# Nine transposes in one block, the state product a chunk later, own outputs behind the third chunk, and one multiply on another engine

## The chip, the cores and the metric

One Trainium2 chip with eight NeuronCores. Every core runs the same program on its own share of the tokens; the cores don't exchange data. The metric is the device time of the slowest core in microseconds (us). A core has TensorE (PE: products into PSUM), VectorE (DVE), ScalarE (ACT), GpSimd (POOL) and SyncE (SP, which issues the transfers here). Each engine runs its own instructions in program order and waits on semaphores for the others.

## The reference

One layer of a streaming encoder over 16 learned meta tokens and 1024 tokens of width 1024, all float32:

```
h = concat(meta, x)
m = mixer(rmsnorm(h, pre_g));  out = (h + rmsnorm(m, post_g))[16:]
mixer: proj = h @ w_in, split into
  A: y_a = a_b * conv3(a_c * a_x) * silu(a_z)                        width 512
  B: silu(causal conv4(x, B, C)) -> chunked state-space scan, 16 heads of 64, 2 groups,
     state 128; y_b = rmsnorm(y * silu(b_z))                         width 1024
  C: layernorm(conv31(c_a * sigmoid(c_g))) -> silu * silu(c_z)       width 512
  out = concat(y_a, y_b, y_c) @ w_out
scan: y = (own-token part: C.B weighted by decays, times x*dt) + C * state + d_skip * x
```

## The kernel before

Each core owns 128 tokens, and computes the scan's state at their start from all 912 tokens ahead of them (zero rows where there are none), in eight tiles of 114 (PT, NPT), by one weighted sum, with no exchange between cores. So branch B's projections (B, x) run over 1040 tokens (L), the rest over 128 own tokens plus a halo.

Products are made in about float32 accuracy from split operands: ScalarE writes w_hi (a rounded copy in fp32r, L437), VectorE writes w_lo = w_raw - w_hi (L1086), and TensorE adds three fp32r products (L707 to L709 in long chunks, L771 to L773 in units, L1033 to L1035 in the output). `split_until(t)` on ScalarE and VectorE makes these halves up to weight tile t; weight tiles come through eight slots, and a tile's transfer starts when the tile eight places ahead of it is used up. Halo tiles (cm, cg, ca, ac, ax) use plain float32 products (L757) with h_own, the normalised inputs of the 158 last tokens, and need no halves.

The order of work is written out by hand for each engine. Start: chunks of the input are split into h_hi (L446, ScalarE) and h_lo (L1094, VectorE), squared (L454) and summed (L1105); TensorE makes their statistics (L789), ScalarE and VectorE root and reciprocal (L1118), and TensorE spreads the factors over partitions (L798), which ScalarE copies to rbc (L468). h_own is one multiply of GpSimd (L376).

Then a loop over n = 1 to 7. Iteration n runs on TensorE: chunk 0 of x tile n, transposes, chunk 1, transposes, half of the state products, chunk 2, the last transposes and the other half; then GROUP[n], four halo tiles or four units (eight at n = 7), and own_y of the tile before in the middle. The scan work of iteration n belongs to x tile n - 1 (head pair n - 1), whose convolution was done in iteration n - 1: VectorE evacuates the chunks (L1130, scaled by rbc), ScalarE makes the first tap (L513), VectorE three more (L1145), ScalarE Silu (L518). `turn` (L913) transposes the 1040 tokens of the tile in nine parts, four and four and one, into one PSUM bank (bT); `expand` (L1333) of VectorE scales each four into xdd; `scale_own` (L585) of ScalarE takes the ninth; `add_state` (L927) sums 8 products into bank bS; `state_copy` (L594) copies it; `own_y` (L945, L946) makes the own outputs and the state's part in bank bY, and `finish_y` (L1342 to L1346) of VectorE adds them. Between these VectorE does the 31 taps of the conformer convolution (L1372, `conf_some`) until iteration 5, then the product of two gates (L1505, ga_ready), whose transposes (L780, turn_gate) TensorE makes in iteration 6; c_mean and c_var are the sums of the layernorm there. `head_b`, `gate_b` and `rest_b` scale, gate and split branch B's outputs, and `out_tile` multiplies them with w_out.

Of the kernel before, what the change touches and what calls it, by code (L numbers as in the profile page):

```python
# [86 lines left out]
def hybrid_mixer_kernel(nc, x_chunks, x_own, w_tiles, w_dt, params, post_g, out):  # L87
# [106 lines left out]

    def prm_col(name, j=0, n=1):
        return prm[:, PRM[name][0] + j:PRM[name][0] + j + n]
# [155 lines left out]
    def _(eng):  # L352
# [19 lines left out]
        eng.wait_ge(prm_in, 16)  # L372
        for h in range(2):
            eng.wait_ge(x_half_in[2, h], 16)
        a = PREFIX - (KC - 1) - CH[2][0]
        eng.tensor_tensor(h_own[:], x_in[2][:, :, a:a + HW], prm_col("pre_g", 0, KD).unsqueeze(2).broadcast_to([P, KD, HW]),  # L376
                          ALU.mult).then_inc(h_own_ready, 1)

# [46 lines left out]
    def _(eng):  # L425
# [22 lines left out]
        def squares(c):  # L448

            eng.wait_ge(h_ready, KD * (c + 1))  # L450
            eng.wait_ge(dtc_done, c + 1)
            if c == 2:
                eng.wait_ge(h_own_ready, 1)
            act(x_in[c][:], x_in[c][:], ACT.Square).then_inc(sq_done, 1)  # L454

# [39 lines left out]
        squares(1)  # L495
        keep_rbc(0)
        squares(2)
# [80 lines left out]
        def scale_own(n):  # L578
# [4 lines left out]
            for h in range(2):  # L583
                cols = slice(HD * h, HD * (h + 1))
                ins = act(xd[n % 2][:, h, cols], ps[:, bT, cols], ACT.Copy, scale=dt[:, NPT, 2 * n + h:2 * n + h + 1])  # L585
# [33 lines left out]
        for n in range(1, N_B):  # L619
# [5 lines left out]
            split_until(x + 2)  # L625
            if n == 1:
                exps(1)
# [16 lines left out]
            if n == 6:  # L644
                eng.wait_ge(cvar_done, 1)
                act(rstd[:], ps[:, bY, 0:P], ACT.Sqrt, bias=prm_col("ln_eps")).then_inc(csd_done, 1)
            first_tap(2 + n, 1, xr[n % 2], xs[n % 2])
            scale_own(n - 1)
            state_copy(n - 1)
# [46 lines left out]
    def _(eng):  # L696
# [153 lines left out]
        eng.wait_ge(h_own_ready, 1)  # L850
# [50 lines left out]
        def turn(n, r):  # L901

            if r == 0:
                eng.wait_ge(silu_done, 3 + n)
            if n == 0 and r == 0:
                eng.wait_ge(cb_ready, 1)
            if r:
                eng.wait_ge(expanded, 2 * n + r)
            elif n:
                eng.wait_ge(own_scaled, n)  # L910
            for i in range(4 if r < 2 else 1):
                a, w = TOK_TILES[4 * r + i]
                last = eng.transpose(ps[0:w, bT, P * i:P * (i + 1)], xs[n % 2][:, a:a + w], ident[:])  # L913
            last.then_inc(turned, 1)

        def add_state(n, half):

            eng.wait_ge(expanded, 2 * n + half + 1)
            if half == 0:
                if n:  # L920

                    eng.wait_ge(state_copied, n)
                else:
                    eng.wait_ge(ea_exp, 3)
                    eng.wait_ge(b_copied, 4)
            for m in range(4 * half, 4 * half + 4):
                last = mm(ps[:, bS, 0:P], b_tok[0:PT, n // 4, m, :], xdd[0:PT, m, :], start=(m == 0), stop=(m == NPT - 1))  # L927
            if half:
                last.then_inc(state_done, 1)

        def own_y(n):
# [9 lines left out]
            if n == N_B - 3:  # L941

                eng.wait_ge(csd_done, 1)
            for h in range(2):
                mm(ps[:, bY, 0:P], xd[n % 2][:, h, :], e_all[:, 2 * n + h, :], start=(h == 0), stop=(h == 1))  # L945
            mm(ps[:, bY, P:2 * P], state[:], c_own[:, n // 4, :], start=True, stop=True).then_inc(y_done, 1)  # L946

        def c_mean():

            eng.wait_ge(csum_done, 2)  # L950
            eng.wait_ge(y_read, N_B - 3)
            mm(ps[:, bY, 0:P], ones_c[:], csum[:, 0, :], start=True, stop=True).then_inc(cmean_done, 1)
# [681 lines left out]
```

## Time and profile before

| | us |
|---|---|
| median of 3 runs | 264.55 (264.35 to 266.47) |
| profiled execution, its own time | 265.32 |
| its span, slowest core (core 2) | 263.6 |
| spans of the eight cores | 261.3 to 263.6 |
| granted TensorE clock, mean of a core | 0.993 to 0.997 |
| TensorE, VectorE, ScalarE, GpSimd busy | 252.5, 219.8, 139.2, 18.8 |

The span goes from the first to the last instruction of a core; the execution's own time holds 1.7 us more around it. Busy time of TensorE is the time in which at least one product is under way; products overlap, so spacings of starts say more than durations. Times below are in us from the span's start unless marked ns.

### The profile page before, as it was taken

How to read it: one execution, taken by the hardware profiler on the slowest of the kernel's cores; microseconds unless marked ns; L12 is line 12 of the kernel's file. 1: busy time of each engine (PE TensorE's matmuls, PEld its weight loads, DVE VectorE, ACT ScalarE, POOL GpSimd, SP SyncE). 2: the span in 40 equal slices, each digit the busy share in tenths (PEclk: the TensorE clock that was granted, in tenths of full speed). 3: DMA queues.
4: the chain of work that ended last, by engine and by line, in shares of the span. 5: the costliest groups of instructions: out<-in, count | busy, mean ns of one | idle time of the engine just before them, and what ended most of it. 6: DMA issues, size and time to landing. Idle time of an engine off the chain costs nothing.

```text
span 263.6 us, 4404 instructions; the slowest of 8 cores (261.3 to 263.6 us)
## 1 busy us (share of the span) xinstructions
PE 252.5 (96%) x1689; PEld 236.4 (90%) x1689; DVE 219.8 (83%) x440; ACT 139.2 (53%) x215; POOL 18.8 (7%) x28
## 2 busy tenths in 40 slices
PE   7899799999999999999999999999999999999991
PEld 7779589999999999999999989999998998788880
DVE  1769993998899967898598899979998659999973
ACT  2869743763697540401214345145286386789843
POOL 3003000000000000000000000000420000012503
PEclk9999999999999999999999999999999999999998
DMA  6999624304510471164067039028118307999922
GB/s 142 293 320 336 227 85 126 116 0 159 185 57 0 160 191 52 62 182 156 0 178 224 0 91 302 7 82 261 57 57 191 154 4 223 295 290 319 294 95 80
DMA packets 11652, 39.87 MB, mean 151 GB/s; under 512 B 1264, under 2 KB 2032, under 8 KB 11632
## 3 DMA queue, kind: packets, MB, share of 16 engines
q1 hardware_dynamic: 11488, 39.54, 48.9%
q8 instruction: 13, 0.21, 0.3%
q10 hardware_dynamic: 144, 0.07, 0.2%
q14 instruction: 7, 0.06, 0.1%
HBM read 39.07 MB, written 0.52 MB: 150 GB/s over the span
## 4 chain that ended last, share of the span: by engine, by line
PE 76%; DMA 8%; DVE 8%; ACT 4%; SPq 2%; issue 1%; DVEq 0%
PE ps L709 12%; PE ps L707 12%; PE ps L708 12%; PE ps L757 11%; PE ps L927 5%; DMA x_in<-x_chunk 5%; DMA w_raw<-w_tiles 4%; PE ps L771 4%; PE ps L772 4%; PE ps L773 4%; PE ps L913 3%; DVE h_lo L1094 2%; PE ps L1033 1%; PE ps L945 1%; DVE w_lo L1086 1%; PE ps L1035 1%
## 5 line engine op out<-in xcount | busy, mean ns | idle before, releaser
L707 PE MATMUL ps<-h_hi,w_hi 128*128 128x346 f32 (+3 forms) x224 | 75.2, 336 | 0.1
L709 PE MATMUL ps<-h_hi,w_lo 128*128 128x346 f32 (+3 forms) x224 | 72.9, 325 | 0.0
L708 PE MATMUL ps<-h_lo,w_hi 128*128 128x346 f32 (+3 forms) x224 | 72.7, 325 | 0.0
L1086 DVE TENSOR_TENSOR w_lo<-w_raw,w_hi 128x1024 fp32r<-128x1024 f32 x42 | 51.1, 1238 | 5.5 <-ACT w_hi L437 5.5
L707 PEld LDWEIGHTS ps<-h_hi,w_hi 128*128 128x128 f32 x224 | 42.2, 188 | 1.6 <-DVE h_lo L1094 1.1
L437 ACT ACTIVATE w_hi<-w_raw 128x1024 fp32r<-128x1024 f32 x42 | 42.0, 1047 | 2.8 <-DMA w_raw<-w_tiles 2.7
L708 PEld LDWEIGHTS ps<-h_lo,w_hi 128*128 128x128 f32 x224 | 42.2, 188 | 0.3
L709 PEld LDWEIGHTS ps<-h_hi,w_lo 128*128 128x128 f32 x224 | 42.1, 188 | 0.4
L513 ACT ACTIVATE xs<-xr,prm 128x694 f32<-128x694 f32 (+1 forms) x16 | 13.1, 821 | 52.8 <-DVE xr L1130 52.8
L757 PE MATMUL ps<-h_own,w_raw 128*128 128x130 f32 (+2 forms) x288 | 37.4, 285 | 0.0
L757 PEld LDWEIGHTS ps<-h_own,w_raw 128*128 128x128 f32 x288 | 35.8, 190 | 0.0
L1372 DVE SCALAR_TENSOR_TENSOR y_c<-u,prm,y_c 128x128 f32<-128x128 f32 x120 | 32.8, 346 | 0.0
L1145 DVE SCALAR_TENSOR_TENSOR xs<-xr,prm,xs 128x1040 f32<-128x1040 f32 x24 | 31.1, 1297 | 1.3 <-ACT xs L513 1.1
L1130 DVE TENSOR_TENSOR xr<-ps,rbc 128x346 f32<-128x346 f32 (+4 forms) x30 | 15.1, 515 | 13.7 <-PE ps L709 11.4
L518 ACT ACTIVATE xs<-xs 128x1040 f32<-128x1040 f32 x8 | 8.6, 1074 | 26.4 <-DVE xs L1145 26.4
L927 PE MATMUL ps<-xdd,b_tok 114*128 114x128 f32 x128 | 16.7, 275 | 0.0
L771 PE MATMUL ps<-w_hi,h_hi 128*128 128x512 f32 x40 | 16.4, 409 | 0.0
L1094 DVE SCALAR_TENSOR_TENSOR h_lo<-x_in,prm,h_hi 128x228 fp32r<-128x228 f32 (+2 forms) x24 | 14.4, 659 | 2.3 <-ACT h_hi L446 2.3
L927 PEld LDWEIGHTS ps<-xdd,b_tok 114*128 114x128 f32 x128 | 15.5, 191 | 0.3
L772 PE MATMUL ps<-w_lo,h_hi 128*128 128x512 f32 x40 | 15.8, 394 | 0.0
L773 PE MATMUL ps<-w_hi,h_lo 128*128 128x512 f32 x40 | 15.7, 393 | 0.0
L446 ACT ACTIVATE h_hi<-x_in,prm 128x228 fp32r<-128x228 f32 (+2 forms) x24 | 12.1, 574 | 3.0 <-DMA x_in<-x_chunk 2.8
(187 smaller groups left out, 363.3 us busy)
## 6 DMA issues: line engine op xcount, KB each, us to landing
w_raw<-w_tiles SPq DMA_DIRECT2D x61, 512.0 KB, 4.9
x_in<-x_chunk SPq DMA_DIRECT2D x2, 940.0 KB, 15.1
x_in<-x_chunk SPq DMA_DIRECT2D x2, 684.0 KB, 11.2
more_raw<-w_tiles SPq DMA_DIRECT2D x2, 512.0 KB, 8.1
x_in<-x_chunk SPq DMA_DIRECT2D x4, 228.0 KB, 7.1
w_raw<-w_tiles SPq DMA_DIRECT2D x2, 256.0 KB, 8.0
pg<-post_g SPq DMA_DIRECT2D x1, 512.0 KB, 10.1
x_tm<-x_own SPq DMA_DIRECT2D x1, 512.0 KB, 10.9
```

The lines of the kernel that those rows point to most:

```text
L437: act(halves("hi", s), halves("raw", s), ACT.Copy).then_inc(whi_done, 1)
L707: mm(dst, hi, h_hi[:, k, a:a + w], start=(k == 0), stop=False)
L708: mm(dst, hi, h_lo[:, k, a:a + w], start=False, stop=False)
L709: last = mm(dst, lo, h_hi[:, k, a:a + w], start=False, stop=(k == KD - 1))
L757: last = mm(ps[:, short_bank(tile), 0:w], w_raw[:, slot(t), k * P:(k + 1) * P], h_own[:, k, HW - w:HW], start=(k == 0), stop=(k == KD - 1))
L771: mm(dst, h_hi[:, k, PREFIX:L], hi, start=(k == 0), stop=False)
L772: mm(dst, h_hi[:, k, PREFIX:L], lo, start=False, stop=False)
L773: last = mm(dst, h_lo[:, k, PREFIX:L], hi, start=False, stop=(k == KD - 1))
L927: last = mm(ps[:, bS, 0:P], b_tok[0:PT, n // 4, m, :], xdd[0:PT, m, :], start=(m == 0), stop=(m == NPT - 1))
L1086: eng.tensor_tensor(halves("lo", s), halves("raw", s), halves("hi", s).bitcast(F32), ALU.subtract).then_inc(wlo_dve, 1)
L1145: ins = eng.scalar_tensor_tensor(dst[:], xr[b][:, k:k + L], w[:, k:k + 1], dst[:], ALU.mult, ALU.add)
L1372: ins = eng.scalar_tensor_tensor(y_c[:, i, :], src, w[:, k:k + 1], y_c[:, i, :], ALU.mult, ALU.add)
```

## The change

Six things, in all of the scan iterations from n = 2 on (iteration 1 keeps its order):

- `turn` makes all nine transposes in one block behind chunk 0, into three PSUM banks (bT, bS, and the end of bY) in place of one. It waits for the Silu, and for the last readers of those banks, all of the tile before.
- `add_state` makes all its eight products (sixteen records) behind chunk 1; both `expand` of VectorE run together behind the evacuation of chunk 0.
- `own_y` runs directly behind chunk 2, and `finish_y` directly behind that chunk's evacuation, ahead of the next split and the taps.
- ScalarE runs `scale_own` behind the first split and `state_copy` behind the first tap; one split moves ahead of the first tap.
- In iteration 6 the gate transposes (ga_t) stand behind the block of nine, c_mean behind the state products, c_var behind the second unit. Around the output, tile 7's transposes run as one block behind the gate transposes z0_t, its state products behind output tile 0, its own_y ahead of output tile 3; VectorE splits output tile OUT0 + 1 before gating, and OUT0 + 11 ahead of the last four y_lo; ScalarE's order changes with them.
- h_own is made on ScalarE by eight ACTIVATEs (128x158), four behind the second Square and four behind the first copy to rbc. The third chunk's squares are summed behind the second reciprocal, not around it.

```diff
+    def turned_at(n, r, rows, i=0, m=1):
+        bank = bT if n == 0 else (bT, bS, bY)[r]
+        a = HALF - P if n and r == 2 else P * i
+        return ps[0:rows, bank, a:a + P * m]
 @gpsimd
-        eng.tensor_tensor(h_own[:], x_in[2][:, :, a:a + HW], prm_col("pre_g", 0, KD)...,
-                          ALU.mult).then_inc(h_own_ready, 1)
 @scalar
+        def own_in(ks):
+            a = PREFIX - (KC - 1) - CH[2][0]
+            for k in ks:
+                act(h_own[:, k, :], x_in[2][:, k, a:a + HW], ACT.Copy, scale=prm_col("pre_g", k)).then_inc(h_own_ready, 1)
         squares(1)
+        own_in(range(KD // 2))
         keep_rbc(0)
+        own_in(range(KD // 2, KD))
         squares(2)
...
             split_until(x + 2)
+            if n > 1:
+                scale_own(n - 1)
+                split_until(x + 3)
...
+            if n > 1:
+                state_copy(n - 1)
             split_until(x + 3)
...
             first_tap(2 + n, 1, xr[n % 2], xs[n % 2])
-            scale_own(n - 1)
-            state_copy(n - 1)
+            if n == 1:
+                scale_own(0)
+                state_copy(0)
...
         quad("z0", ACT.Silu)
+        scale_own(n)
         split_until(OUT0 + 2)
         quad("z1", ACT.Silu)
+        split_until(OUT0 + 5)
         head_b(0, 4)
-        split_until(OUT0 + 5)
-        scale_own(n)
         state_copy(n)
 @tensor
+        def turn(n, rs=range(3)):
+            if n:
+                eng.wait_ge(silu_done, 3 + n)
+                eng.wait_ge(expanded, 2 * n)
+                eng.wait_ge(own_scaled, n)
+                eng.wait_ge(state_copied, n)
+                eng.wait_ge(y_read, n)
+            if n == N_B - 2:
+                eng.wait_ge(csd_done, 1)
...
             long_chunk(x, 0)
...
+                turn(n - 1)
+            if n == 6:
+                eng.wait_ge(ga_ready, 1)
+                turn_gate("ga_t", g_tok[0])
...
             long_chunk(x, 1)
...
+                add_state(n - 1)
+            if n == 6:
                 c_mean()
-            if n > 1:
-                add_state(n - 1, 0)
...
-            turn(n - 1, 2)
-            add_state(n - 1, 1)
+            long_chunk(x, 2)
...
+                own_y(n - 1)
...
-                if i == (1 if t[0] in HALO else 3):
-                    own_y(n - 1)
...
+                    turn(n)
...
         out_tile(0)
-        add_state(n, 0)
+        add_state(n)
         out_tile(1)
-        turn(n, 2)
-        add_state(n, 1)
         out_tile(2)
         turn_gate("z1_t", g_tok[0])
+        own_y(n)
         out_tile(3)
-        own_y(n)
 @vector
-        sum_squares(2, (4,))
         inverse(1)
-        sum_squares(2, (2, 1))
+        sum_squares(2)
...
             expand(n - 1, 0)
+            if n > 1:
+                expand(n - 1, 1)
...
             evac_long(("x", n), 1)
-            expand(n - 1, 1)
...
+            if n > 1:
+                finish_y(n - 1)
             split_until(x + 5)
...
-                if i == (1 if t[0] in HALO else 3):
-                    finish_y(n - 1)
...
         expand(n, 1)
+        split_until(OUT0 + 1)
         gate_b(0, 4, "z0_t").then_inc(s_evac[SI["z0_t"] % 2], 1)
...
-        split_until(OUT0 + 10)
+        split_until(OUT0 + 11)
         for i in range(4, N_B):
             rest_b(i)
```

## Rows read from the trace of the kernel before

**Rows 1.** The page: busy us (share) of TensorE, and its granted clock in tenths.

```profile
PE 252.5 (96%) x1689; PEld 236.4 (90%) x1689; DVE 219.8 (83%) x440; ACT 139.2 (53%) x215; POOL 18.8 (7%) x28
...
PEclk9999999999999999999999999999999999999998
```

**Rows 2.** Waits of TensorE, whole span: line, releaser, us in all, times, longest.

```profile
PE ps L798 <- DVE r_tok L1118: 1.5, 1, 1.5
...
PE ps L1033 <- DVE w_lo L1086: 0.6, 2, 0.3
```

**Rows 3.** L1094's list (ns min/median/max), then the timeline 21 to 44: start, us.

```profile
L1094 DVE SCALAR_TENSOR_TENSOR h_lo<-x_in,prm,h_hi x24: 451/570/2750, 8.7 to 30.1; 128x228 fp32r<-128x228 f32 x8, 128x342 fp32r<-128x342 f32 x8, 128x470 fp32r<-128x470 f32 x8
...
23.67 5.84 DVE L1094 SCALAR_TENSOR_TENSOR h_lo<-x_in,prm,h_hi 128x470 fp32r<-128x470 f32 x6
...
29.52 1.30 DVE L1094 SCALAR_TENSOR_TENSOR h_lo<-x_in,prm,h_hi 128x470 fp32r<-128x470 f32 x2
...
23.97 2.56 POOL L376 TENSOR_TENSOR h_own<-x_in,prm 128x1264 f32<-128x1264 f32 x1 [20.73 <-DMA x_in<-x_chunk]
...
29.65 0.41 PE L798 MATMUL ps<-ident,r_tok 114*128 114x114 f32 x2 [1.48 <-DVE r_tok L1118]
...
26.30 2.47 ACT L454 ACTIVATE x_in<-x_in 128x2736 f32<-128x2736 f32 x1
...
30.85 3.35 ACT L454 ACTIVATE x_in<-x_in 128x3760 f32<-128x3760 f32 x1 [0.40 <-DVE h_lo L1094]
...
34.85 2.11 DVE L1105 TENSOR_TENSOR x_in<-x_in 128x1880 f32<-128x1880 f32 x1
...
36.99 1.82 DVE L1105 TENSOR_TENSOR x_in<-x_in 128x940 f32<-128x940 f32 x2
...
41.11 0.89 PE L789 MATMUL ps<-ones_d,x_in 128*114 128x1 f32 x8
```

**Rows 4.** Timeline of VectorE and of TensorE around the output, 230 to 255.

```profile
230.95 0.69 DVE L1333 TENSOR_TENSOR xdd<-ps,dt_dec 114x512 f32<-114x512 f32 x1 [0.70 <-PE ps L913]
...
232.15 6.40 DVE L1086 TENSOR_TENSOR w_lo<-w_raw,w_hi 128x1024 fp32r<-128x1024 f32 x5
...
254.73 0.50 PE L1033 MATMUL ps<-w_hi,y_hi 128*128 128x512 f32 x1 [0.34 <-DVE w_lo L1086]
```

**Rows 5.** Timeline of TensorE where chunk 0 ends in iteration 3.

```profile
122.15 0.60 PE L913 MATMUL ps<-ident,xs 128*114 128x128 f32 x4
...
122.75 0.32 PE L708 MATMUL ps<-h_lo,w_hi 128*128 128x346 f32 x1
```

**Rows 6.** Waits of TensorE on core 1.

```profile
core 1 of [0, 1, 2, 3, 4, 5, 6, 7], span 262.9 us
...
PE ps L798 <- DVE r_tok L1118: 0.8, 1, 0.8
```

**Rows 7.** ScalarE's groups by shape: busy us, mean ns, idle before.

```profile
L546 ACT ACTIVATE sg<-sg 128x158 f32<-128x158 f32 x4 | 1.2, 332 | 2.7 <-DVE sg L1235 2.7
```

**Rows 8.** Timeline of iteration 2, VectorE, ScalarE and TensorE, 109 to 122.

```profile
110.15 1.22 DVE L1086 TENSOR_TENSOR w_lo<-w_raw,w_hi 128x1024 fp32r<-128x1024 f32 x1
...
117.84 0.28 DVE L1342 TENSOR_TENSOR ytmp<-ps,ea 128x128 f32<-128x128 f32 x1
...
118.95 1.29 DVE L1145 SCALAR_TENSOR_TENSOR xs<-xr,prm,xs 128x1040 f32<-128x1040 f32 x1
...
120.28 1.07 ACT L518 ACTIVATE xs<-xs 128x1040 f32<-128x1040 f32 x1 [8.76 <-DVE xs L1145]
...
114.54 0.39 PE L946 MATMUL ps<-c_own,state 128*128 128x128 f32 x2
```

**Rows 9.** Timeline of iterations 4 to 6.

```profile
156.37 0.52 DVE L1130 TENSOR_TENSOR xr<-ps,rbc 128x346 f32<-128x346 f32 x1
...
185.09 0.60 PE L913 MATMUL ps<-ident,xs 128*114 128x128 f32 x4
...
186.12 0.69 DVE L1505 TENSOR_TENSOR g_tok<-g_tok,g_tok 128x512 f32<-128x512 f32 x1
```

More of the change, by code:

```diff
@@ L193, in hybrid_mixer_kernel @@
     bT, bS, bY = 5, 6, 7
+    y_own, y_state, conf_stat = (ps[:, bY, P * i:P * (i + 1)] for i in range(3))
+    def turned_at(n, r, rows, i=0, m=1):
+        bank = bT if n == 0 else (bT, bS, bY)[r]
+        a = HALF - P if n and r == 2 else P * i
+        return ps[0:rows, bank, a:a + P * m]
     def prm_col(name, j=0, n=1):
@@ L371, in _ @@
                           pattern=[[1, P]], channel_multiplier=-1).then_inc(consts, 1)
[L372 to L376, printed above, removed]
-                          ALU.mult).then_inc(h_own_ready, 1)
         def split_until(t0, t1):
@@ L899, in c_by_b, with add_state @@
             last.then_inc(cb_done, 1)
-        def turn(n, r):
-            if r == 0:
+        def turn(n, rs=range(3)):
+            if n:
                 eng.wait_ge(silu_done, 3 + n)
[L905 to L909, printed above, removed]
-                eng.wait_ge(own_scaled, n)
[L911 to L926, printed above, removed]
+                eng.wait_ge(expanded, 2 * n)
+                eng.wait_ge(own_scaled, n)
+                eng.wait_ge(state_copied, n)
+                eng.wait_ge(y_read, n)
+            if n == N_B - 2:
+                eng.wait_ge(csd_done, 1)
+            for r in rs:
+                if n == 0:
+                    if r:
+                        eng.wait_ge(expanded, r)
+                    else:
+                        eng.wait_ge(silu_done, 3)
+                        eng.wait_ge(cb_ready, 1)
+                for i in range(4 if r < 2 else 1):
+                    a, w = TOK_TILES[4 * r + i]
+                    last = eng.transpose(turned_at(n, r, w, i), xs[n % 2][:, a:a + w], ident[:])
+                last.then_inc(turned, 1)
+        def add_state(n):
+            if n:
+                eng.wait_ge(state_copied, n)
+            else:
+                eng.wait_ge(ea_exp, 3)
+                eng.wait_ge(b_copied, 4)
+            for m in range(NPT):
+                if m % 4 == 0:
+                    eng.wait_ge(expanded, 2 * n + 2 if n else m // 4 + 1)
                 last = mm(ps[:, bS, 0:P], b_tok[0:PT, n // 4, m, :], xdd[0:PT, m, :], start=(m == 0), stop=(m == NPT - 1))
-            if half:
-                last.then_inc(state_done, 1)
+            last.then_inc(state_done, 1)
         def own_y(n):
@@ L983, in _ @@
             long_chunk(x, 1)
[L984 to L998 removed]
+            if n == 1:
+                turn(0, [1])
+                broadcast_cum(3)
+            else:
+                add_state(n - 1)
+            if n == 6:
+                c_mean()
+            long_chunk(x, 2)
+            if n == 1:
+                turn(0, [2])
+                add_state(0)
+            else:
+                own_y(n - 1)
             for i, t in enumerate(GROUP[n]):
@@ L1003, in _ @@
                     unit(*t)
-                if n == N_B - 2 and i == 0:
+                if n == 6 and i == 1:
                     c_var()
-                if i == (1 if t[0] in HALO else 3):
-                    own_y(n - 1)
-                if n == N_B - 1:
-                    if i == 5:
-                        eng.wait_ge(*short_free_after("z0"))
-                        turn_gate("z0_t", g_tok[1])
-                        turn(n, 0)
-                    if i == 7:
-                        turn(n, 1)
+                if n == 1 and i == 1:
+                    own_y(0)
+                if n == N_B - 1 and i == 5:
+                    eng.wait_ge(*short_free_after("z0"))
+                    turn_gate("z0_t", g_tok[1])
+                    turn(n)
         n = N_B - 1
@@ L1341, in finish_y @@
             eng.wait_ge(ea_exp, n // 2 + 1)
-            step(eng.tensor_tensor(ytmp[:], ps[:, bY, P:2 * P], ea[:, n, :], ALU.mult))
+            step(eng.tensor_tensor(ytmp[:], y_state, ea[:, n, :], ALU.mult))
             after()
-            eng.tensor_tensor(ytmp[:], ps[:, bY, 0:P], ytmp[:], ALU.add).then_inc(y_read, 1)
+            eng.tensor_tensor(ytmp[:], y_own, ytmp[:], ALU.add).then_inc(y_read, 1)
             eng.wait_ge(y_read, n + 1)
@@ L1496, in _ @@
                     split_until(x + 6)
-                if i == (1 if t[0] in HALO else 3):
-                    finish_y(n - 1)
+                if n == 1 and i == 1:
+                    finish_y(0)
             if n >= 4:
```

41 lines of the change are left out of this document (18 added, 23 removed).

## The prediction

> **What bounds the kernel now.** I read the page's totals first, then TensorE's waits, then the engines' order around each wait. TensorE is busy for 96% of the span at a granted clock of nine tenths or more, and all its waits after the first 30 us come to under 1 us as the waits view lists them [rows 1, 2]. So the order of the scan's products costs nothing by itself; only waits can be won or lost. Of these one is large: at 29.65 us the transposes of the first norm factors (L798) start after 1.48 us of waiting for a reciprocal of VectorE [rows 2, 3]. That reciprocal stands behind six h_lo instructions, which take 5.84 us from 23.67 on where the two behind it take 1.30 us: six would be 3.8. The list of that line has its longest at 2750 ns, so one instruction holds all the excess. GpSimd's h_own multiply runs from 23.97 for 2.56 us beside just these [rows 3]. At the end the last output tile's first product (254.73) waits for a w_lo of VectorE [rows 4]; VectorE has no idle time above 0.4 us from 230.95 on, so VectorE, not TensorE, sets the end.
>
> **Does a block of transposes save switches?** A run of four transposes starts at 122.15 and the second product behind it at 122.75 [rows 5]: 0.60 us for four transposes and one product. Inside longer runs of the same view transposes start 0.11 apart and these products 0.16 apart, so four and one are 0.60. A change between fp32r products and fp32 transposes costs nothing that shows. Grouping nine transposes, then sixteen state products, is worth 0 by itself, between -0.1 and +0.1 us over the kernel.
>
> **h_own on ScalarE.** Removed: the 2.56 us on GpSimd. The h_lo of 2750 ns becomes one of about 0.69, so VectorE reaches the reciprocal 2.06 us sooner. TensorE's wait ahead of L798 is 1.48 us [rows 3], less than that, so all of it goes. By starts it is some 0.2 us more, because neighbours overlap on TensorE (the four transposes from 122.15 show 0.60 us where their starts take 0.44): I take -1.6, from -1.7 to -1.4. The cores differ: the slowest waits 1.5 us there, the second slowest (span 262.9) 0.8 [rows 2, 6], which with the overlap makes a gain of about 1.0.
> Added: eight ACTIVATEs of 128x158. The same shape elsewhere on ScalarE takes 332 ns [rows 7]; overlapped with its neighbour 0.33 at most. Four go behind the second Square (26.30 + 2.47 = 28.77), in time that ScalarE otherwise waits out: hidden. Four go ahead of the third Square, behind a short copy of about 0.35: 28.77 + 1.3 + 0.35 + 1.3 = 31.7, and 3.35 of Square end at 35.1, against 34.2 before [rows 3]. Then come the sums of VectorE, 2.1 + 1.8 us [rows 3], now behind the second reciprocal: 39.1 to 39.4. TensorE's third statistics (L789) start at 41.11 before and now want to start at 39.5. So the cover is just enough: cost 0 to 0.6, I take 0.1.
> The Trainium skill (ScalarE: Activation LUTs, Rules for kernel authors) budgets about 0.3 us for an ACTIVATE plus 0.83 ns per element. For 158 elements this would be 0.43 us each, the third Square would end about 0.8 us later, and the statistics would wait for nearly that. The row has 0.33, and I go by the row.
>
> **Scan iterations 2 and 3: the new wait.** Before, the third transposes (0.11) and half of the state products (0.89) stood behind the third chunk. Now they stand ahead of it, so the chunk's end, and with it all that VectorE does behind it, comes 1.0 us later, while the next block of transposes is due at the same time. VectorE also does finish_y first, and that must await own_y. From the rows of iteration 2 [rows 5, 8]: the chunk now ends where those transposes and products ended before, at 110.52 by the timeline. own_y is four products at 0.11 and the last two with 0.39 us, plus some latency for VectorE to see it, so finish_y starts at 111.45. From the w_lo at 110.15 to the end of the last tap, 118.95 + 1.29 = 120.24, VectorE does without a break just what it will do from finish_y on, only in another order (finish_y came after the second tap): 10.1 us. So the last tap ends at 111.45 + 10.1 = 121.55. ScalarE's Silu, which starts 0.04 after it and takes 1.07, ends at 122.66. TensorE wants its transposes at 122.15. That is a wait of 0.55 us, where 0.8 us was to spare. In iteration 3 the same work has the same 0.8 to spare (the sum is the same to 0.05), hence another 0.55. Bounds: 0.2 and 0.9 each. Queued behind the waiting transposes is everything of TensorE, so all of it is lost: +1.1.
>
> **Iterations 4 and 5.** VectorE is behind here: the evacuation of the third chunk (156.37) comes straight from other work, with no idle time ahead of it [rows 9]. So the later end of the chunk costs nothing. It starts iteration 4 later by the late Silu, and gains back perhaps 0.3 per iteration where ScalarE splits one tile ahead of the first tap. With finish_y (from 117.84 to the tap at 118.95, less an evacuation of 0.2: 0.9 us [rows 8]) ahead of the taps, Silu ends some 0.25 us before it is wanted in iteration 4 and with 0 to spare in 5: cost 0, up to 0.5 each.
>
> **Iteration 6: the gate transposes.** They move from behind chunk 1 to directly behind the block of nine. They need the product of two gates, which ends at 186.81 and whose place at the end of iteration 5's VectorE work is unchanged. TensorE starts its scan transposes at 185.09 and is through the nine at 186.07 [rows 9]. It would wait 0.8 us (0.3 to 1.2), with all behind it. Before, 4 us of chunk 1 covered this. +0.8. The variance step goes behind a second unit and own_y, about 2 us later, and so does the Silu behind it; that one had 2.4 us to spare. 0.
>
> **Iteration 7 and the output.** On TensorE the gate transposes wait some 0.6 us longer, and on ScalarE scale_own(7) now holds up the w_hi of the first output tile until the nine transposes are done: VectorE, which idled 0.70 us before 230.95 and about 0.6 within the five w_lo from 232.15 [rows 4], now idles about 1.5 us there in one piece. From there VectorE's work is the same in sum (w_lo of tile 11 ahead of four y_lo is an exchange). I get -0.1, from -0.5 to +0.8. Loads: the slots of the last burst come free 0.7 to 1.0 us later because own_y and the state products are ahead of them. The profiled core's last tile already waited 0.4 us for its load, so there this shows in full, +0.7; on cores whose load is early it is hidden.
>
> **Sum.** Slowest core: -1.6 + 0.1 + 1.1 + 0.8 - 0.1 = +0.3, with its late load +1.0. Second slowest (262.9): -1.0 + 1.9 = +0.9 or, with the load, +1.5, so 263.8 to 264.4. Both end near 264.4 against a span of 263.6: +0.8. The profiled execution took 265.32 with that span, so 266.1 for its like; the median of the runs shown is 264.55, 0.77 under it, and the forecast is 265.3.
>
> **Rivals.**
> 1. The waits do not come. If VectorE's chain is 0.5 us shorter than I sum, and the gate product early, only the start's gain is left: 264.55 - 1.3 = 263.2. For it: each new wait is under 1 us. Against it: the spacings are measured, and the 1.0 us by which the third chunk ends later is a plain count of instructions.
> 2. VectorE's lag grows (slower by over 1%). Place: iterations 4 and 5, where it is behind already. Finish_y ahead of the taps pushes the Silu; with no slack left each further 0.1 us in VectorE's or ScalarE's order is a wait of TensorE, and ScalarE's state copy now stands ahead of w_hi splits that VectorE awaits. It decides from 0.3 us more than I sum. Price: 0.5 to 0.8 in each of four iterations beside the waits above, +2.5 to +3: 267.6.
> 3. ScalarE's eight instructions cost more than the row, and the third statistics wait 0.8 to 1.0: the start's gain is halved, 266.2.
> 4. The change does nothing that shows: every wait falls on an engine with slack, and h_lo stays long for another reason than GpSimd: 264.6.
>
> **Chances.** Forecast (264.6 to 266.4) 0.57; rival 1 0.18; rival 2 0.12; rival 3 0.07; rival 4 0.06. A change of under 1% (2.6 us) can hardly be told from none with this kernel. Only a part of rival 1 with a gain at the output too passes -1%: faster 0.04. Rival 2: slower 0.12. Within: 0.84. The range reaches from 263.0 (rival 1) to 267.2 (the forecast with its upper bounds; most of rival 2 is left out).
>
> **What would show it.** h_lo with no instruction over 0.8 us, and no wait of L798's like; the transposes of iterations 3 and 4 start 0.5 us after the last chunk-0 product has made room, behind a Silu; 0.8 us ahead of the first gate transposes near 186; VectorE idle 1.5 us before the w_lo of the first output tile. The prediction is wrong if the waits behind Silu are absent or if TensorE's waits in the scan come to over 3 us.

## The result, and the profile after

| | before | after |
|---|---|---|
| median, us | 265.32 (7 runs, 264.35 to 267.46) | 269.84 (7 runs, 268.43 to 270.93 and one of 300.49; 269.66 without that one) |
| ratio after/before, 95% interval | | 1.0165 (1.0131 to 1.02) |
| profiled execution, its own time | 265.32 | 270.93 |
| spans of the eight cores | 261.3 to 263.6 | 265.3 to 269.2 |

The change made the kernel slower by 4.4 us, or 1.65%, where the forecast was 265.3 and no difference that can be told. Left out of every ratio and of the experiments' medians are executions in which cores ran at a lower granted clock (the one of 300.49) or that took over 1.5% more than their kernel's fastest, and out of the mean spans below the cores at the lower clock.

The page of after: busy us (share), and the granted clock in tenths. It answers to [rows 1].

```profile
PE 255.3 (95%) x1689; PEld 239.2 (89%) x1689; DVE 217.7 (81%) x440; ACT 142.6 (53%) x223; POOL 18.4 (7%) x27
...
PEclk9869999999999999999999999999999999999998
```

Neither says much: the clock is as before, no engine has much more to do. The waits of TensorE on the slowest core (line, releaser, us in all, times, longest) answer to [rows 2]:

```profile
PE ps L773 <- DVE tc L1253: 3.1, 2, 1.6
PE ps L843 <- POOL ident L364: 1.7, 1, 1.7
PE ps L736 <- ACT h_hi L448: 1.5, 2, 1.1
PE ps L736 <- ACT w_hi L490: 0.6, 1, 0.6
PE ps L796 <- ACT g_tok L565: 0.7, 1, 0.7
PE ps L773 <- DVE xr L1149: 0.2, 1, 0.2
```

The first row is new, and the largest. L773 is the products of a halo tile, L1253 the evacuation of one. The wait for r_tok is gone. L796 is turn_gate, here for z0_t. The rows of L736 and L843 lie in the first 20 us, where the core awaits its input.

**Where the time lies, by stretches.** TensorE's order is fixed and its products start at even spacings, so the distance between two landmarks of its timeline measures a stretch to some hundredths. Between the first product of chunk 0 in one iteration and that in the next (start minus start, median of eight cores; their values agree to 0.06 us, but for one core of before whose last stretch is 0.5 longer):

| stretch | before | after |
|---|---|---|
| iteration 1 | 24.70 | 24.70 |
| iteration 2 | 22.06 | 23.84 |
| iteration 3 | 22.02 | 23.82 |
| iteration 4 | 20.47 | 20.50 |
| iteration 5 | 20.44 | 20.43 |
| iteration 6 | 21.34 | 21.34 |
| chunk 0 of iteration 7 to the last product | 54.55 | 54.81 |

The sum of the differences is 1.78 + 1.80 + 0.03 - 0.01 + 0.26 = 3.9 us. What comes ahead of iteration 1 differs from core to core by 1.7 us in this profile of before and by 3.8 in that of after, with the arrival of the input, so there only means over many cores can be compared. The mean span, over the cores of all runs, is 262.2 before and 266.2 after: 4.0 us. So iterations 2 and 3 hold nearly all of it.

**The place.** VectorE and TensorE in iteration 2 of after, slowest core (start, us, instruction, idle time before it); it answers to [rows 8]:

```profile
113.09 0.52 DVE L1149 TENSOR_TENSOR xr<-ps,rbc 128x346 f32<-128x346 f32 x1 [2.10 <-PE ps L725]
113.76 0.29 DVE L1360 TENSOR_TENSOR ytmp<-ps,ea 128x128 f32<-128x128 f32 x1
...
114.68 1.22 DVE L1105 TENSOR_TENSOR w_lo<-w_raw,w_hi 128x1024 fp32r<-128x1024 f32 x1
115.82 2.71 DVE L1390 SCALAR_TENSOR_TENSOR y_c<-u,prm,y_c 128x128 f32<-128x128 f32 x10
118.44 0.28 DVE L1253 TENSOR_TENSOR tc<-ps,rbc 128x130 f32<-128x130 f32 x1
...
112.89 0.60 PE L965 MATMUL ps<-e_all,xd 128*128 128x128 f32 x4
...
113.56 3.74 PE L773 MATMUL ps<-h_own,w_raw 128*128 128x130 f32 x32
118.87 3.81 PE L773 MATMUL ps<-h_own,w_raw 128*128 128x130 f32 x32 [1.57 <-DVE tc L1253]
```

The four halo tiles share two PSUM banks. So the third may start only when VectorE has evacuated the first, and that evacuation, which ends at 118.72, stands behind the last chunk's evacuation, finish_y, a split and ten conformer taps. The same three places in before, slowest core:

```profile
109.72 0.52 DVE L1130 TENSOR_TENSOR xr<-ps,rbc 128x346 f32<-128x346 f32 x1 [1.06 <-PE ps L709]
...
113.91 0.29 DVE L1235 TENSOR_TENSOR tc<-ps,rbc 128x130 f32<-128x130 f32 x1
...
114.76 3.74 PE L757 MATMUL ps<-h_own,w_raw 128*128 128x130 f32 x32
```

Before, the evacuation of the last chunk started at 109.72, that of the first halo tile ended at 114.20, and the third halo tile started at 114.76. With the starts of both kernels:

| | before | after |
|---|---|---|
| from the last chunk's evacuation to the end of the first halo tile's | 114.20 - 109.72 = 4.48 | 118.72 - 113.09 = 5.63 |
| from that evacuation to where TensorE wants the third halo tile | 114.76 - 109.72 = 5.04 | 4.04 |

The 4.04 is 118.87 less the wait less 113.09, the wait being 1.74 by the spacing of starts (the row shows 1.57, since products overlap). VectorE has 1.15 more to do: finish_y's 0.92, and 0.2 in which it awaits own_y. TensorE has 1.00 less: one transpose block and eight state products no longer follow the last chunk. Before there were 0.56 us between the two ends, of which 0.15 is the time from an evacuation's end to the product that it releases (118.72 to 118.87). So 0.41 was to spare, and 1.15 + 1.00 - 0.41 = 1.74 us are lost, in each of the two iterations. Another 0.08 goes with each wait, as the product behind it is 0.19 from its next neighbour where the others are 0.11 apart.

**The other steps.** The start, iteration 6 and the end of iteration 7 in after (the list of L1113 in ns min/median/max, then timelines); they answer to [rows 3, 4, 9]:

```profile
L1113 DVE SCALAR_TENSOR_TENSOR h_lo<-x_in,prm,h_hi x24: 447/570/707, 8.6 to 30.8; 128x228 fp32r<-128x228 f32 x8, 128x342 fp32r<-128x342 f32 x8, 128x470 fp32r<-128x470 f32 x8
...
31.72 0.41 PE L814 MATMUL ps<-ident,r_tok 114*128 114x114 f32 x2
...
38.21 3.94 DVE L1124 TENSOR_TENSOR x_in<-x_in 128x1880 f32<-128x1880 f32 x3
42.07 1.22 DVE L1105 TENSOR_TENSOR w_lo<-w_raw,w_hi 128x1024 fp32r<-128x1024 f32 x1
43.20 0.93 DVE L1149 TENSOR_TENSOR xr<-ps,rbc 128x342 f32<-128x342 f32 x2
...
44.28 0.91 PE L773 MATMUL ps<-h_own,w_raw 128*128 128x132 f32 x6 [0.22 <-DVE xr L1149]
...
190.99 1.14 PE L936 MATMUL ps<-ident,xs 128*114 128x128 f32 x9
191.97 0.60 PE L796 MATMUL ps<-ident,g_tok 128*128 128x128 f32 x4
...
233.00 0.63 PE L796 MATMUL ps<-ident,g_tok 128*128 128x128 f32 x4 [0.70 <-ACT g_tok L565]
```

The long h_lo is gone (longest 707 ns where it was 2750), and the waits view has none ahead of L814. In its place the first halo product, at 44.28, waits for an evacuation that VectorE makes behind all the sums and a split; by starts this wait is 0.35 to 1.17 us on the eight cores. In iteration 6 the gate transposes (191.97) follow the block of nine without a wait. z0_t waits 0.85 us by starts, where it waited 0.26 before.

### The profile page after: what moved, and what is told of

Its sections match the earlier page's. It is cut to its first block and busy times, and to the rows that moved or that the text cites. A ratio compares the mean times of both kernels' runs of the same rounds, so it can differ in the third digit from the quotient of the medians.

```text
span 269.2 us, 4419 instructions; the slowest of 8 cores (265.3 to 269.2 us)
## 1 busy us (share of the span) xinstructions
PE 255.3 (95%) x1689; PEld 239.2 (89%) x1689; DVE 217.7 (81%) x440; ACT 142.6 (53%) x223; POOL 18.4 (7%) x27
## 5 line engine op out<-in xcount | busy, mean ns | idle before, releaser
L773 PE MATMUL ps<-h_own,w_raw 128*128 128x130 f32 (+2 forms) x288 | 37.5, 286 | 3.4 <-DVE tc L1253 3.1
L773 PEld LDWEIGHTS ps<-h_own,w_raw 128*128 128x128 f32 x288 | 35.8, 190 | 3.7 <-issue 3.7
L949 PE MATMUL ps<-xdd,b_tok 114*128 114x128 f32 x128 | 15.6, 275 | 0.0
L396 POOL TENSOR_TENSOR csum<-y_c 128x256 f32<-128x256 f32 x1 | 2.3, 2263 | 188.0 <-DVE y_c L1390 188.0
L1113 DVE SCALAR_TENSOR_TENSOR h_lo<-x_in,prm,h_hi 128x228 fp32r<-128x228 f32 (+2 forms) x24 | 12.4, 575 | 2.3 <-ACT h_hi L448 2.3
```

The source lines that it names most:

```text
L773: last = mm(ps[:, short_bank(tile), 0:w], w_raw[:, slot(t), k * P:(k + 1) * P], h_own[:, k, HW - w:HW], start=(k == 0), stop=(k == KD - 1))
```

## The experiments

Ten kernels were run, each in three rounds against the kernel before, whose median in these was 265.0 to 265.3. "Mean span" is the mean over the cores of all runs of a kernel; that of the kernel before is 262.2 or 262.3 each time, and it is steadier than the slowest core's time. The theory throughout: the loss is the waits that TensorE shows, in full, and the first of them is the halo tiles' banks.

**1. The ten taps behind the halo tiles, in after.** Iterations 2 and 3 get the order that 4 to 7 have:

```diff
-            if n < 4:
+            if n == 1:
                 conf_some(10)
             for i in range(4):
...
-            if n >= 4:
+            if n >= 2:
                 conf_some(10)
```

> The changed kernel with one thing moved: in iterations 2 and 3 VectorE makes its ten conformer taps behind the four halo tiles and not ahead of them; finish_y stays early. Theory T (the third halo tile of iterations 2 and 3 waits 1.74 us for its PSUM bank, that is for the first tile's evacuation, which now stands behind a later chunk end, finish_y, a split and ten taps): ten taps are 2.6 us, so both waits of 1.74 us go, and no Silu wait comes. Time 3.5 us under the changed kernel, less up to 0.8 us of a wait for the gate product in iteration 6 that the two waits have hidden: 1.002 to 1.006 of the kernel before. Rival R (finish_y's own wait for own_y, or the sharing of PSUM banks, holds VectorE and TensorE): the waits stay at 1.2 us or more each, ratio 1.013 to 1.017.

Measured: 266.52 us, ratio 1.0049 (1.0009 to 1.0089), mean span 263.2. Iterations 2 and 3 last 22.02 and 22.01, as in the kernel before. Timeline of iteration 2 (another core and time than above), and of iteration 6:

```profile
112.44 0.52 DVE L1149 TENSOR_TENSOR xr<-ps,rbc 128x346 f32<-128x346 f32 x1 [2.10 <-PE ps L725]
...
114.03 1.22 DVE L1105 TENSOR_TENSOR w_lo<-w_raw,w_hi 128x1024 fp32r<-128x1024 f32 x1
115.17 0.29 DVE L1253 TENSOR_TENSOR tc<-ps,rbc 128x130 f32<-128x130 f32 x1
...
112.91 7.31 PE L773 MATMUL ps<-h_own,w_raw 128*128 128x130 f32 x64
...
186.73 1.14 PE L936 MATMUL ps<-ident,xs 128*114 128x128 f32 x9
188.32 0.66 PE L796 MATMUL ps<-ident,g_tok 128*128 128x128 f32 x4 [0.45 <-DVE g_tok L1528]
```

The evacuation starts at 115.17, 2.7 us after the chunk's and no longer 5.4, and the 64 halo products run in one piece. TensorE is earlier by 3.6 us in iteration 6, and now the wait ahead of the gate transposes appears: 0.62 by starts (0.45 in the row), and iteration 6 lasts 22.02 where it lasted 21.34. The mean span fell by 3.0: 2 x 1.74 less that 0.62 is 2.9. By stretches it is 1.82 + 1.81 - 0.68 = 2.95. So the cause of the loss is shown, and also that the large wait had hidden a smaller one.

**2. finish_y back behind the second halo tile (iterations 2 and 3), in after.** This takes 1.15 from VectorE's chain and leaves the 1.00 by which the chunk ends later.

```diff
-            if n > 1:
+            if n > 3:
                 finish_y(n - 1)
...
-                if n == 1 and i == 1:
-                    finish_y(0)
+                if n < 4 and i == 1:
+                    finish_y(n - 1)
```

> The changed kernel with finish_y of iterations 2 and 3 back behind the second halo tile; the conformer taps stay ahead of the halo tiles. Theory T: the first evacuation comes 1.2 to 1.3 us sooner (finish_y 0.9 and its wait 0.3), so each wait of 1.74 us shrinks to 0.45 to 0.55 us and does not go, because the chunk still ends 1.0 us later than before. Time 2.4 us under the changed kernel, ratio 1.006 to 1.010. Rival R: if finish_y's handshake with own_y is all of it, both waits go, ratio 1.002 to 1.005.

Measured: 268.43 us (3 runs), ratio 1.0121 (1.0033 to 1.0209), mean span 264.3. TensorE in iteration 2:

```profile
116.22 3.03 PE L773 MATMUL ps<-h_own,w_raw 128*128 128x130 f32 x25 [0.42 <-DVE tc L1253]
```

By starts the wait is 0.58 us in each of the iterations, against 1.00 - 0.41 = 0.59 from the table above. The wait ahead of the gate transposes is 0.41. From after's mean span: 266.2 - 2 x 1.16 + 0.41 = 264.3, as measured. The median of the slowest cores lies above what was expected, within its wide interval.

**3. Only more work ahead of the evacuation, in before.** The six taps behind chunk 0 are made with the ten, in iterations 2 and 3; nothing else is changed, TensorE's order least of all.

```diff
-            conf_some(6)
+            if n not in (2, 3):
+                conf_some(6)
...
             if n < 4:
-                conf_some(10)
+                conf_some(16 if n > 1 else 10)
```

> The kernel before with none of the change, but in iterations 2 and 3 six conformer taps (1.6 us) moved from behind chunk 0 to ahead of the halo tiles, so sixteen stand there. Theory T: the evacuation of the first halo tile then comes 1.6 us later; some 0.5 us were to spare, so the third halo tile waits 0.9 to 1.1 us in each of the two: ratio 1.006 to 1.009. Rival (VectorE has time enough there, and only finish_y or the banks of the new order make the wait): no wait, 0.998 to 1.002.

Measured: 267.19 us, ratio 1.0094 (1.0053 to 1.0134), mean span 264.6. VectorE and TensorE in iteration 2:

```profile
112.05 4.29 DVE L1372 SCALAR_TENSOR_TENSOR y_c<-u,prm,y_c 128x128 f32<-128x128 f32 x16
116.25 0.29 DVE L1235 TENSOR_TENSOR tc<-ps,rbc 128x130 f32<-128x130 f32 x1
...
111.29 3.74 PE L757 MATMUL ps<-h_own,w_raw 128*128 128x130 f32 x32
...
116.69 1.58 PE L757 MATMUL ps<-h_own,w_raw 128*128 128x130 f32 x12 [1.00 <-DVE tc L1235]
```

Sixteen taps take 4.29 and ten 2.71: 1.58 more, and 1.58 - 0.41 = 1.17. The waits are 1.15 by starts, a little over what was expected, and the mean span grew by 2.4. So three sizes of delay (1.00, 1.58, 2.15) give 0.58, 1.15 and 1.74, each 0.41 to 0.43 under the delay: the slack of the kernel before is 0.41 us here.

**4. The start alone, in before.** h_own by the eight ACTIVATEs, and the new order of the sums; the scan as before. The core of it:

```diff
         squares(1)
+        own_in(range(KD // 2))
         keep_rbc(0)
+        own_in(range(KD // 2, KD))
         squares(2)
...
-        sum_squares(2, (4,))
         inverse(1)
-        sum_squares(2, (2, 1))
+        sum_squares(2)
```

> The kernel before with only h_own on ScalarE and the third chunk's squares summed behind the second reciprocal. Theory T: the long h_lo is gone and with it the wait of 0.6 to 1.5 us ahead of the second spread, but the third statistics and the first halo product together wait 0.35 to 1.8 us more, so the start gains 0.2 us in the mean of the cores: ratio 0.997 to 1.001. Rival S (the start gains its 1.4 us in full, and the scan loses that much more): ratio 0.993 to 0.996.

Measured: 264.80 us, ratio 0.9977 (0.9944 to 1.0011), mean span 262.0. The list of h_lo, then VectorE and TensorE near 40 us on one core:

```profile
L1096 DVE SCALAR_TENSOR_TENSOR h_lo<-x_in,prm,h_hi x24: 450/570/703, 8.7 to 27.2; 128x228 fp32r<-128x228 f32 x8, 128x342 fp32r<-128x342 f32 x8, 128x470 fp32r<-128x470 f32 x8
...
34.79 3.94 DVE L1107 TENSOR_TENSOR x_in<-x_in 128x1880 f32<-128x1880 f32 x3
38.65 1.22 DVE L1088 TENSOR_TENSOR w_lo<-w_raw,w_hi 128x1024 fp32r<-128x1024 f32 x1
39.79 0.93 DVE L1132 TENSOR_TENSOR xr<-ps,rbc 128x342 f32<-128x342 f32 x2
...
40.86 1.36 PE L759 MATMUL ps<-h_own,w_raw 128*128 128x132 f32 x10 [0.56 <-DVE xr L1132]
```

The start's gain is nearly all given back 10 us later. In the two kernels with the scan's change or without: the wait ahead of the spread falls from 0.94 to 1.82 (mean of eight cores 1.38) to 0.27; the first halo product, which never waited, now waits 0.35 to 1.17 (mean 0.84 in after, 0.68 in this run). The halo tile's bank is that of a chunk of B1, whose evacuation stands behind all the sums and the split of x tile 0. 1.11 gained less 0.84 and less 0.1 ahead of the third statistics is 0.2 by the profile of after, and 0.4 by this one; the mean span shows 0.1 to 0.2.

**5. The start with those evacuations ahead of the split,** on top of experiment 4:

```diff
-        split_until(TI["x", 0])
         evac_long(B0, 1)
         evac_long(B1, 1)
+        split_until(TI["x", 0])
```

> The kernel before with h_own on ScalarE, the new order of the sums, and one more thing: VectorE evacuates the two second B chunks ahead of the split of the first x tile. Theory T: the halo product of cm waited 0.35 to 1.2 us for the PSUM bank of those chunks, behind a split of 1.14 us; with the evacuations first this wait goes (under 0.1 us), and a wait of 0 to 0.7 us for the third sums stays on the cores whose input comes late. Gain over the kernel before 1.0 us in the mean: ratio 0.994 to 0.998. Rival (the wait is for the sums or for h_own): the wait at the halo product stays at 0.35 us or more.

Measured: 264.78 us, ratio 0.9989 (0.9952 to 1.0027), mean span 261.4. The wait ahead of the halo product is gone on all cores (0.03 at most); ahead of the third statistics 0.1 to 0.4 stay on three. The gain is less than the 1.0 expected, and the ratio lies above its range. So the start's true worth is 0.8 us of mean span, which the slowest core's time doesn't resolve.

**6. The scan's change alone.** After, with h_own on GpSimd and the sums as before.

```diff
+        eng.tensor_tensor(h_own[:], x_in[2][:, :, a:a + HW], prm_col("pre_g", 0, KD)...,
+                          ALU.mult).then_inc(h_own_ready, 1)
...
         squares(1)
-        own_in(range(KD // 2))
         keep_rbc(0)
-        own_in(range(KD // 2, KD))
```

> The changed kernel with h_own back as one multiply of GpSimd and the squares summed as before; all of the scan's and the output's new order stays. Theory T: twice 1.74 us in iterations 2 and 3, 0.6 us more ahead of z0_t, less about 0.4 around the output: 3.7 us over the kernel before, ratio 1.013 to 1.017. Rival S: 1.018 or more, since the changed kernel's whole loss and the start's gain of 1.4 us would have to come from here.

Measured: no ratio, since only one execution counts (268.73 us); mean span 265.9. The profile shows 1.74 us twice ahead of the third halo tile and 0.85 ahead of z0_t, to the hundredth as in after, and the old wait ahead of the spread, 0.93 to 1.52. As a timing it is inconclusive; it shows that the scan's waits come without the new start, as experiment 4 shows the start's without the new scan.

**7. The gate transposes back behind chunk 1, on top of experiment 1.**

```diff
                 turn(n - 1)
-            if n == 6:
-                eng.wait_ge(ga_ready, 1)
-                turn_gate("ga_t", g_tok[0])
...
             else:
+                if n == 6:
+                    eng.wait_ge(ga_ready, 1)
+                    turn_gate("ga_t", g_tok[0])
                 add_state(n - 1)
```

> The changed kernel with the ten taps behind the halo tiles and, in iteration 6, the gate transposes back behind chunk 1. Theory T: the wait of 0.62 us ahead of them goes, chunk 1 covers it, all else as without this edit: waits left are 0.6 us more than before ahead of z0_t, the start's, and 0.25 at the first output tile. Ratio 1.001 to 1.004. Rival (the gate product comes later with VectorE's lag wherever it is awaited): a wait of over 0.3 us stays near 190.

Measured: 268.05 us (4 runs), ratio 1.0117 (1.0055 to 1.0179): the time missed what was expected, though the wait is gone. Six of the profiled cores end 54.8 us after chunk 0 of iteration 7, as in after; two take 56.2 and 58.8. The slowest, core 4, near its end:

```profile
252.99 1.06 ACT L439 ACTIVATE w_hi<-w_raw 128x1024 fp32r<-128x1024 f32 x1 [3.85 <-DMA w_raw<-w_tiles]
...
254.08 1.23 DVE L1105 TENSOR_TENSOR w_lo<-w_raw,w_hi 128x1024 fp32r<-128x1024 f32 x1 [2.52 <-ACT w_hi L439]
...
255.36 0.50 PE L1054 MATMUL ps<-w_hi,y_hi 128*128 128x512 f32 x1 [2.74 <-DVE w_lo L1105]
```

A weight tile's transfer landed late, and ScalarE, VectorE and TensorE followed in turn. Four executions are too few for the slowest core's time to average such loads out. The mean span is 262.8, 0.3 below experiment 1, and the median span 262.35, 0.55 below. Whether the moved step caused the late loads was asked again in experiments 8 and 9.

**8. All mended:** experiments 1, 5 and 7 together, and in iteration 7 finish_y behind the taps, so that they, the Silu and z0_t's source behind it don't wait for it:

```diff
-            if n > 1:
+            if 1 < n < 7:
                 finish_y(n - 1)
...
-                if n == 1 and i == 1:
-                    finish_y(0)
+                if n == 1 and i == 1 or n == 7 and i == 3:
+                    finish_y(n - 1)
```

> The changed kernel with all four places mended: taps behind the halo tiles, gate transposes behind chunk 1, evacuations ahead of the split at the start, and finish_y of iteration 7 behind the taps. Theory T: the wait ahead of z0_t is back to 0.26 to 0.3 us, and of the waits of TensorE against the kernel before only gains are left (start -1.0, first output tile -0.2): ratio 0.993 to 0.998. Rival (the block order costs something by itself, apart from these four waits): 1.000 or more.

Measured: 264.12 us (10 runs, 262.51 to 264.89), ratio 0.9947 (0.991 to 0.9984), mean span 260.6. This beats both kernels, the one before by 0.5%. Waits of TensorE on its slowest core:

```profile
core 1 of [0, 1, 2, 3, 4, 5, 6, 7], span 262.7 us
...
PE ps L843 <- POOL ident L364: 1.7, 1, 1.7
PE ps L736 <- ACT w_hi L490: 1.0, 1, 1.0
PE ps L1054 <- DVE w_lo L1105: 0.8, 2, 0.5
PE ps L740 <- DVE w_lo L1187: 0.2, 1, 0.2
```

Nothing of the scan is left in it. The wait ahead of z0_t, expected at 0.26 to 0.3, is gone as well. From chunk 0 of iteration 7 to the last product are 53.92 us on five cores, 0.63 less than before.

**9. The same with the gate transposes left where the change puts them** (the edit of experiment 7 not made).

> This is the kernel with all four mendings (conformer taps behind the halo tiles in iterations 2 and 3, evacuations of the second B chunk ahead of the split of x tile 0, finish_y of iteration 7's tile back behind the taps), except that the gate transposes of iteration 6 stand where the change put them, directly behind the block of nine. Theory (each wait that TensorE shows is lost in full, and the order around it decides nothing else): the wait ahead of the gate transposes is back, and now that nothing of TensorE is late it is 0.6 to 0.8 us, so the time is 0.6 to 0.8 us above that of the kernel with all four mendings, 264.7 to 264.9, ratio to before 0.997 to 0.998. Rival (moving the gate transposes back brings the late loads of the output that were seen with it, by freeing weight slots at another time): this kernel has no such loads, and its time is at or below 264.1; mean core span at or below 260.7 us.

Measured: 264.48 us, ratio 0.9979 (0.9941 to 1.0016), mean span 261.4. Iteration 6 in this kernel:

```profile
183.90 1.14 PE L936 MATMUL ps<-ident,xs 128*114 128x128 f32 x9
185.50 0.66 PE L796 MATMUL ps<-ident,g_tok 128*128 128x128 f32 x4 [0.47 <-DVE g_tok L1528]
```

The wait is back, 0.64 by starts, the mean span is 0.75 above experiment 8, and the time 0.36, less than the 0.6 to 0.8 expected. So moving the gate transposes back gains what the wait costs. Whether it brings late loads stays open. With the move the stretch to the end is longer than its shortest by 0.3 or more on two cores of eight in experiment 7, three in experiment 8 and one in experiment 10; without it on one core of before and three of experiment 2, and on none of after and of experiments 1 and 9.

**10. The mended scan with the old start** (experiment 8, h_own on GpSimd, the old sums and evacuations).

> The regrouped scan with three mendings (conformer taps behind the halo tiles in iterations 2 and 3, the gate transposes of iteration 6 back behind chunk 1, finish_y of iteration 7's tile back behind the taps), and the start as the kernel before has it: h_own on GpSimd, the old order of the sums. Theory (the start is worth 0.3 to 1 us, the regrouping itself about as much, by the waits that it removes at the end of iteration 7): h_lo has its long instruction again and the spread waits 0.9 to 1.5 us; all waits of the scan stay away; the time is 0.5 to 1.1 us above the kernel with all four mendings, 264.6 to 265.2, ratio 0.997 to 0.999. Rival (regrouping saves TensorE time by itself, through fewer changes between transposes and fp32r products): the time is at or below 263.8, ratio 0.994 or less, though the start is the old one.

Measured: 265.15 us, ratio 0.9991 (0.9956 to 1.0026), mean span 261.6. The list of h_lo and TensorE's waits on core 7:

```profile
core 7 of [0, 1, 2, 3, 4, 5, 6, 7], span 262.3 us
...
L1111 DVE SCALAR_TENSOR_TENSOR h_lo<-x_in,prm,h_hi x24: 450/572/2747, 7.3 to 29.4; 128x228 fp32r<-128x228 f32 x8, 128x342 fp32r<-128x342 f32 x8, 128x470 fp32r<-128x470 f32 x8
...
PE ps L812 <- DVE r_tok L1135: 1.6, 1, 1.6
```

The long h_lo and its wait are back on six cores. On cores 1 and 4, the slowest, whose input came late, no h_lo takes over 703 ns: there VectorE was at the sums when GpSimd made h_own, and one sum took 2379 ns where it takes 397 elsewhere, and 2687 where it takes 635. The mean span is 1.0 above experiment 8, of which experiment 5 had shown 0.8. The regrouped scan by itself is worth 262.2 - 261.6 = 0.6, and all of that lies behind iteration 6: its stretches for iterations 2 to 6 are 22.01, 22.01, 20.50, 20.43 and 21.33, against 22.06, 22.02, 20.47, 20.44 and 21.34 before. The rival, that grouping transposes saves time as such, falls: 0.05 us in five iterations. Of what is gained behind them, 0.4 are waits: before had 0.26 ahead of z0_t, 0.39 ahead of the second output tile and 0.23 later on, and here there are 0.22 and 0.28. The other 0.2 lies in no wait, and no run settles what it is.

## Why the prediction was wrong

The forecast of 265.3 (263.0 to 267.2) missed 269.84: by 4.5 us, and by 2.6 at the near end of the range.

**The step that failed** is "Scan iterations 2 and 3: the new wait". Its premise was right: the last chunk ends 1.0 us later, and finish_y comes ahead of the taps. Its sum for VectorE was right: in the prediction the last tap ends at 121.55, and the evacuation of the chunk would start 0.2 after 110.52, so 10.83 us; measured are 122.57 + 1.29 - 113.09 = 10.77. But it followed VectorE's chain to one reader only, the Silu and the transposes behind it. The first item on that chain that TensorE awaits is not the last tap but the first halo tile's evacuation, because a halo tile two places on uses its bank; and every number for it stood in the timeline of before: 0.41 us to spare against a delay of 2.15. The prediction took the sum of the work as unchanged ("just what it will do from finish_y on, only in another order"). The order was what mattered: finish_y moved from behind that evacuation to ahead of it. The term is 1.74 in place of 0.55, twice, and had it been seen it would have made the sum +3.2 in place of +0.8, and the time 267.7. Of the other 2.1 us, 0.8 is where the forecast started from: 264.55 was the median of three runs, and over seven it is 265.32. The largest of the rest is the start, forecast at -1.5 and measured at -0.1 to -0.2; the 0.8 of iteration 6 and the 0.7 for late loads, which did not come, go the other way.

Both things that the prediction named as signs of being wrong came about: no wait behind a Silu, and over 3 us of waits in the scan (2 x 1.74).

**The predicted wait behind the Silu** did not come. In after the Silu of iteration 2 ends at 124.96, and the transposes start at 126.33. VectorE ran from the evacuation to that Silu without a pause, so without the 1.74 by which TensorE was late they would have been due at 124.59, before its end: some 0.4 to 0.5 would have been lost. That is argued, not shown. In experiment 1 the taps of the next tile no longer stand behind the ten, and the wait is absent for that reason.

**Iteration 6,** +0.8 forecast: 0 in after, where TensorE had been pushed 3.6 us later while VectorE kept its pace, and 0.62 in experiment 1, 0.64 in experiment 9. The mechanism was right, its size within its bounds.

**Iteration 7,** z0_t: +0.6 forecast, 0.85 - 0.26 = 0.59 measured, and all of it was lost ahead of the output, where the prediction's -0.1 rested on VectorE setting the end. VectorE's idle time ahead of the first output tile's w_lo came as forecast, 1.35 us in one piece where 1.5 was summed. The stretch from iteration 7 on grew by 0.26, since 0.3 is gained elsewhere in it (the second output tile waited 0.4 before, the first waits 0.25 now). The +0.7 for late loads did not come in after.

**The start.** The mechanism was right in its first half: h_lo is short and the wait is gone on every core. The term "-1.6 + 0.1" was mis-sized, and a part of it was missing. On the core that it was read from the wait was 1.82 by starts, so -1.6 fits; in the mean of the cores it was 1.38, and 0.27 is left on each. The +0.1 fits the third statistics, but it looked at them alone. The evacuations behind the sums and the first halo product behind them were not followed; they cost 0.84. Net -0.1 to -0.2. The ACTIVATEs cost what was forecast: four take 1.36 and 1.37 us.

```profile
30.65 1.36 ACT L462 ACTIVATE h_own<-x_in,prm 128x158 f32<-128x158 f32 x4
...
32.42 1.37 ACT L462 ACTIVATE h_own<-x_in,prm 128x158 f32<-128x158 f32 x4
```

The list of these eight has 413 to 420 ns for one, and by the rows above four take 1.36 us, 0.34 each, as neighbours overlap. The Trainium skill (ScalarE: Activation LUTs, Rules for kernel authors) budgets about 0.3 us for an ACTIVATE and 0.83 ns per element, by which one of these would be 0.43 us, an estimate; the trace agrees for a single one. The Trainium skill (ScalarE: Activation LUTs, What ACT_TABLE_LOAD costs) states that ACTIVATEs back to back overlap by about 93 ns, and the trace agrees: 0.416 less 0.093 is 0.32, and three such and one whole make 1.39.

**Iterations 4 and 5, and grouping itself,** both forecast at 0: measured +0.03, -0.01 and 0.05. Right.

**Rivals.** None held the cause. Rival 2 (267.6, waits that grow with VectorE's lag) came nearest to the measured time, with the wrong place (iterations 4 and 5) and the wrong reader, so that nearness is luck. Its chance of 0.12 went with that place; iterations 2 and 3, where ten taps stand ahead of the halo tiles, deserved it.

## What to carry to other kernels

When work on one engine moves ahead of other work, list every item behind it up to the point where the order is the same again, and for each item the next reader and the next writer of its buffer; compare each with its own slack, not the last one alone. A wait costs what the delay exceeds the slack by, and the slack can be read from the timeline before: the buffer's release, the start that needs it, and the time from one to the other. Remove the largest wait and look again, since it hides smaller ones behind it; and compare fixed landmarks of a hand-ordered engine's timeline, which settle hundredths where the slowest core's time settles microseconds.

## What the runs showed of the hardware

One VectorE h_lo (128x470) took 2745 to 2786 ns on all eight cores of the kernel before, while GpSimd ran h_own (2.30 to 2.71 us), and 702 to 707 ns on all eight of after, where GpSimd doesn't. It is one instruction that is long, not several that are slower, and it ends 0.50 or 0.51 us after GpSimd's does on each core. Where h_own met the sums instead (experiment 10, cores 1 and 4), one sum was long by 1.98 and 2.05 us. The Trainium skill (SBUF — State Buffer, SBUF: two separate sides) says that a VectorE instruction with two SBUF inputs and a GpSimd one that reads SBUF exclude each other for a whole instruction; the trace agrees, as the excess of 2.05 us lies in a single row and vanishes with the GpSimd instruction.

The slowest core is another from run to run, and its excess shows in two places: ahead of iteration 1, with the input's arrival (its start lies between 69.9 and 71.5 us on the cores of before, 70.1 and 73.9 in after), and at a late weight load at the end (2.7 us on one core of experiment 7). What decides when such a load is late stayed open: the stretch from iteration 7 on was longer than on the other cores by 0.5 on one core of before, by up to 1.0 on three of experiment 2, by 1.4 and 4.0 on two of experiment 7, by 0.3 to 1.0 on three of experiment 8, and on none of after; no run changed the loads themselves.
